# Mixture-of-experts stage of a decoder step: entries of one expert and up to 64 of its tokens with plain fp32 weights, in place of groups of 128 slots with split weights

## The diff under test

The unit of work becomes an *entry*: one expert and up to 64 of the tokens that chose it. The router writes a plan of entries (up to 26, in the order of the experts), with each token's place in each expert's list. For an entry all 12 pieces of its expert are loaded, and nothing is split:

- A piece of any matrix has rows of 8 KB in memory: w1 and w3 are read as `(p k) n`, so partition p takes four neighbouring rows. There are 12 slots, the four `w_raw` and eight more in the memory that the split parts had. SP waits for `free`, which PE counts up when it has used a piece.
- The matmuls are plain fp32 with 64 tokens as stationary operand. Two matmuls side by side make the two halves of the output columns, one into PSUM partitions 0 to 63, the other into 64 to 127.
- A gather has 128 rows of 4 KB (each token row as two half rows). The ids and the next entry's 0/1 matrix are made at the head of the loop body; the transposes of the next entry and of the hidden rows stand ahead of the ninth piece.
- The give-back has 6 units of four fp32r matmuls, two row halves of 64 side by side, with an add of 1024 columns each.
- `phase_out` loads the first entry's 12 pieces: four as before, eight as PE ends its last four pieces of `w_out`. The cast of the first pieces on ACT during the router is gone. The router's tables on DVE are made for 16 experts and 26 entries.

The core of the diff:

```diff
-def expert_piece(sp, m, io, e0, n):
-
-    mat, e = ORDER[n % CHUNKS // 4]
-    c = n % 4
-    src = {"w1": io["expert_w1"], "w3": io["expert_w3"], "w2": io["expert_w2"]}[mat][0, bass.ds(e0 + e, 1)]
+CHUNKS = 12
+
+def expert_piece(sp, m, io, e, n):
+
+    mat, c = ("w1", "w3", "w2")[n // 4], n % 4
+    src = {"w1": io["expert_w1"], "w3": io["expert_w3"], "w2": io["expert_w2"]}[mat][0, bass.ds(e, 1)]
     if mat == "w2":
-        part, dst = src[:, c * P:(c + 1) * P, :].rearrange("e p n -> p (e n)"), view(m.ring[n % RING][:], (1, D))
+        part = src[:, c * P:(c + 1) * P, :].rearrange("e p n -> p (e n)")
     else:
-        part, dst = src[:, c * 512:(c + 1) * 512, :].rearrange("e (k p) n -> p (e k) n", p=P), m.ring[n % RING][:]
-    sp.dma_start(dst, part).then_inc(m.ex_landed[n % RING], 16)
+        part = src[:, c * 512:(c + 1) * 512, :].rearrange("e (p k) n -> p (e k n)", p=P)
+    sp.dma_start(view(m.expert_slots[n][:], (1, D)), part).then_inc(m.ex_landed[n], 16)
...
             for n in range(RING):
                 sp.wait_ge(z.low, 4 * NCH - 3 + n)
                 expert_piece(sp, m, io, 0, n)
+            for q in range(4):
+                sp.wait_ge(z.used, 4 * NCH + 1 + q)
+                for n in (RING + 2 * q, RING + 2 * q + 1):
+                    expert_piece(sp, m, io, 0, n)
...
+            with pe.Fori(0, count(pe)) as w:
+                pe.wait_ge(x_ready, w * 2 + 2)
+                for n in range(CHUNKS):
...
+                    if n == 8:
+                        pe.wait_ge(added, w * UNITS + UNITS)
+                        pe.wait_ge(x_in, w * 16 + 32)
+                        turn_x()
+                        pe.wait_ge(gated, w + 1)
+                        for b in range(2):
+                            mm = pe.transpose(B[:, 0, b * P:(b + 1) * P], hid[:, b * P:(b + 1) * P], I)
+                        mm.then_inc(h_turned, 1)
+                        pe.wait_ge(h_ready, w + 1)
+                    pe.wait_ge(landed[n], w * 16 + 16)
+                    if mat < 2:
                         for j in range(4):
...
+                            for fh in range(2):
+                                mm = pe.matmul(A[fh * HALF:fh * HALF + HALF, mat, :256], XT[:, c % 2, j, c // 2, :],
+                                               ring[n][:, j, fh * 256:fh * 256 + 256], start=(c == 0 and j == 0), stop=(c == 3 and j == 3))
+                    else:
+                        for b in range(2):
+                            for fh in range(2):
+                                mm = pe.matmul(Y[fh * HALF:fh * HALF + HALF, b, :], hT[:, c % 2, c // 2, :],
+                                               ring[n][:, 2 * b + fh, :], start=(c == 0), stop=(c == 3))
+                    mm.then_inc(free, 1)
```

More of the change, by code:

```diff
@@ L50 @@
 NPCH = IN_W // PCH
+HALF = 64
+NEXP = 16
+ENTRIES = 26
 def bucket(dist):
@@ L2128, in phase_route @@
[L2128 to L2131, removed]
+        lgle = sb("rt_logits", [P, 15, 4])
+        lg, le = lgle[:, :3, :], lgle[:, 3:, :]
@@ L2252, in _ @@
[L2252 to L2261, removed]
@@ L2508, in _ @@
+            entries = count(pe)
+            pe.wait_ge(y_low, entries * 2 + 2)
+            pe.wait_ge(DT_ready, entries + 1)
+            pe.wait_ge(x_ready, entries * 2 + 2)
+            for u in range(UNITS):
+                if u >= 2:
+                    pe.wait_ge(last_added, u - 1)
+                give_back(u).then_inc(last_back, 1)
         @block.scalar
         def _(act):
-            act.sem_inc(free, RING)
-            def split(w, n):
-                act.wait_ge(free, w * CHUNKS + (n + 1))
-                act.wait_ge(landed[n % RING], w * (CHUNKS // RING * 16) + (n // RING + 1) * 16)
-                split_high(act.copy, high[n % RING][:], ring[n % RING][:]).then_inc(w_high, 1)
@@ new lines, in _ @@
+            act.sem_inc(DT_ready, 1)
+            with act.Fori(0, count(act)) as w:
+                act.wait_ge(free, w * CHUNKS + 4)
+                act.activation(s1[:], A[:, 0, :256], ACT.Silu).then_inc(silu, 1)
+                act.wait_ge(back, w * UNITS + UNITS)
+                act.wait_ge(DT_next, w + 1)
+                act.copy(DT[:].bitcast(F32R), DTn[:]).then_inc(DT_ready, 1)
+                act.wait_ge(h_turned, w + 1)
+                act.copy(view(hT[:, 0, 0, :], (1, 256)), B[:, 0, :256]).then_inc(h_ready, 1)
+                act.wait_ge(free, w * CHUNKS + CHUNKS)
+                for b in range(2):
+                    split_high(act.copy, yh[:, b, :], Y[:, b, :]).then_inc(y_high, 1)
@@ L2615, in _ @@
-            for n in range(12):
-                dve.wait_ge(last_back, n + 1)
-                add_back(n, (A if n % 4 < 2 else B)[:, n % 2, :], last_added)
+                dve.wait_ge(D_turned, w + 1)
+                dve.tensor_copy(gsl[:], A[:, 1, 511:512]).then_inc(g_ready, 1)
+                dve.wait_ge(DT_ready, w + 1)
+                dve.tensor_copy(DTn[:, :T], A[:, 1, :T]).then_inc(DT_next, 1)
+                places(w + 1)
+                take_ids(w + 1)
+                for u in range(UNITS):
+                    dve.wait_ge(back, w * UNITS + (u + 1))
+                    add_back(u, added)
@@ new lines, in _ @@
+                dve.wait_ge(silu, w + 1)
+                dve.wait_ge(free, w * CHUNKS + 8)
+                dve.scalar_tensor_tensor(out=hid[:], in0=A[:, 1, :256], scalar=gsl[:], in1=s1[:], op0=ALU.mult, op1=ALU.mult).then_inc(gated, 1)
+                take_x(w + 1)
+                for b in range(2):
+                    dve.wait_ge(y_high, w * 2 + (b + 1))
+                    split_low(dve, ysb[:, b, :], Y[:, b, :], yh[:, b, :]).then_inc(y_low, 1)
+            for u in range(UNITS):
+                dve.wait_ge(last_back, u + 1)
+                add_back(u, last_added)
@@ L2691, in weights_memory @@
 def weights_memory(nc, m, scope):
-    sb = lambda n: scope.enter_context(nc.sbuf_tensor(n, [P, 4, 512], F32, side="right"))
-    m.ring, m.high, m.low = ([sb(f"{n}{i}") for i in range(RING)] for n in ("w_raw", "w_high", "w_low"))
+    sb = lambda s, n: s.enter_context(nc.sbuf_tensor(n, [P, 4, 512], F32, side="right"))
+    m.ring = [sb(scope, f"w_raw{i}") for i in range(RING)]
+    with ExitStack() as s:
+        m.high, m.low = zip(*((sb(s, f"w_high{i}"), sb(s, f"w_low{i}")) for i in range(RING)))
+    m.expert_slots = m.ring + [sb(scope, f"expert_slot{i}") for i in range(RING, CHUNKS)]
 def decoder_step(nc, io):
```

463 lines of the change are left out of this document (160 added, 303 removed).

## What the kernel has to compute

```python
D_MODEL = 2048; MOE_GROUPS = 4; EXPERTS_PER_GROUP = 4; INNER_TOP_K = 2; D_EXPERT = 512

def hier_moe(h, lp):                      # h: RMS-normed rows, 320 x 2048
    g_logits = x @ router_group_w + router_group_b
    g_star, g_prob = argmax(g_logits), max(softmax(g_logits))
    e_logits = those of group g_star: x @ router_expert_w + router_expert_b
    top_v, top_i = top_k(e_logits, 2)
    gate = g_prob * softmax(top_v), zero for all other experts of the 16
    hid = silu(x @ expert_w1[e]) * (x @ expert_w3[e])      # 2048 -> 512, per expert
    y = sum over e of (hid * gate[e]) @ expert_w2[e]       # 512 -> 2048
```

## Baseline

| | us |
|---|---|
| Three executions | 1847.62, 1847.01, 1842.51 (median 1847.01) |
| Span of the profiled execution | 1848.2 |
| First expert-weight matmul starts | 1229.68 |
| Last expert-weight matmul ends | 1830.04 |

### Profiler output for the unedited kernel

How to read it: one execution, slowest core, us unless ns; L and a number is a source line. 1 busy time by engine, 2 the same in 40 slices (tenths; PEclk the granted TensorE clock), 3 DMA queues, 4 the chain that set the end, 5 groups by cost and what they waited for, 6 DMA issues and landing times. The chain is left out here.

```text
span 1848.2 us, 28212 instructions
## 1 busy us (share of the span) xinstructions
PE 1548.8 (84%) x9312; PEld 1224.3 (66%) x9312; DVE 1154.3 (62%) x1673; ACT 831.7 (45%) x1079; POOL 255.0 (14%) x350
## 2 busy tenths in 40 slices
PE   3899999989968988877414599759999999999997
PEld 2799998555547765554302477547887787788786
DVE  4243342564323656656797734467899789889788
ACT  4132231343424634433202423435776677677575
POOL 0100002443110025654420000010000000000000
PEclk9999999999965769989657699869999999999999
DMA  5844458999633548996100563149999999999996
GB/s 161 227 145 132 144 143 147 176 160 150 91 80 62 212 85 187 212 206 166 22 0 4 160 228 127 66 153 324 354 358 319 336 367 325 346 376 331 324 366 251
DMA packets 325268, 370.73 MB, mean 201 GB/s; under 512 B 193829, under 2 KB 227906, under 8 KB 314834
## 3 DMA queue, kind: packets, MB, share of 16 engines
q1 hardware_dynamic: 309506, 326.66, 58.4%
q0 software_dynamic: 14544, 43.01, 10.3%
q10 hardware_dynamic: 1152, 0.26, 0.1%
HBM read 361.79 MB, written 19.47 MB: 206 GB/s over the span
## 5 line engine op out<-in xcount | busy, mean ns | idle before, releaser
L154 DVE TENSOR_TENSOR w_low<-w_raw,w_high 128x2048 fp32r<-128x2048 f32 x212 | 484.7, 2290 | 115.6 <-ACT w_high L150 115.0
L150 ACT CAST w_high<-w_raw 128x2048 fp32r<-128x2048 f32 x212 | 405.3, 1916 | 196.0 <-PE ex_A L161 98.0
L159 PE MATMUL ex_A<-w_high,ex_XT_high 128*128 128x512 f32 x512 | 204.5, 399 | 0.0
L160 PE MATMUL ex_A<-w_low,ex_XT_high 128*128 128x512 f32 x512 | 203.0, 397 | 0.0
L161 PE MATMUL ex_A<-w_high,ex_XT 128*128 128x512 f32 x512 | 202.8, 396 | 0.0
L159 PE MATMUL proj_acc<-w_in_high,hT_high 128*128 128x296 f32 x448 | 135.2, 302 | 14.0 <-DVE w_in_low L154 14.0
L450 POOL DMA_DIRECT2D cmp_pages<-in_cache_kv_cmp x128 | 87.6, 688 | 384.1 <-issue 384.1
L160 PE MATMUL proj_acc<-w_in_low,hT_high 128*128 128x296 f32 x448 | 135.1, 302 | 0.0
L161 PE MATMUL proj_acc<-w_in_high,hT_low 128*128 128x296 f32 x448 | 134.8, 301 | 0.0
L573 PE MATMUL cmp_zps<-cmp_xT,cmp_w1s 128*128 128x512 f32 (+1 forms) x288 | 119.4, 570 | 10.3 <-DVE cmp_xT L627 6.7
L154 DVE TENSOR_TENSOR w_in_low<-w_in_slot,w_in_high 128x1184 fp32r<-128x1184 f32 x56 | 76.5, 1390 | 80.2 <-ACT w_in_high L150 80.2
(11 more groups left out here) (526 smaller groups left out, 2819.4 us busy)
## 6 DMA issues: line engine op xcount, KB each, us to landing
w_raw<-in_expert_w SPq DMA_DIRECT2D x196, 1024.0 KB, 5.3
w_in_slot<-in_w_in SPq DMA_DIRECT2D x56, 592.0 KB, 4.9
cmp_pages<-in_cache_kv_cmp POOLq DMA_DIRECT2D x128, 128.0 KB, 7.7
cmp_pages<-in_cache_kv_cmp SPq DMA_DIRECT2D x128, 128.0 KB, 6.6
w_raw<-in_w_out SPq DMA_DIRECT2D x16, 1024.0 KB, 7.0
sel_k_rows<-in_cache_kv_sel POOLq DMA_DIRECT2D x64, 128.0 KB
sel_k_rows<-in_cache_kv_sel SPq DMA_DIRECT2D x64, 128.0 KB, 3.7
sel_v_rows<-in_cache_kv_sel SPq DMA_DIRECT2D x64, 128.0 KB, 3.6
```

What stands on the lines that cost most here:

```text
L150: return copy(high.bitcast(F32R), x)
L154: return dve.tensor_tensor(low.bitcast(F32R), x, high, ALU.subtract)
L159: pe.matmul(out, r(a_high), r(b_high), start=start, stop=False)
L160: pe.matmul(out, r(a_high), r(b_low), start=False, stop=False)
```

## Timing with the edit

The kernel now needs 5.3% less time.

The changed kernel takes 1748.02 us in the median of four executions (1745.75 to 1754.61) against 1844.76 us for the kernel before, run beside it. The ratio is 0.9473, with a 95% interval of 0.9449 to 0.9497. The forecast was 1755 us.

What follows compares the result with a forecast made beforehand. PE bounded the kernel before; after the change transfers would, at 31.2 us an entry. 1230 + 479.4 + 20 + 6 = 1735.4, PE's last piece to 1737, tail 17: 1754, forecast 1755 us, range 1730 to 1815.

Steps and rivals of the forecast that it cites:

- The transfers' sum: Expert stage: 1230 + 479.4 for 192 pieces + 20 for 16 gathers + 6 us gives 1735.4, at 0.42 MB/us.
- Rival B: Loop transfers don't quicken: 1866 us at the loop's mean of 343 GB/s, 1802 at 383; chance 0.06.
- The transfers set the pace: Expert loop: transfers need 31.2 us for an entry, PE 28.6, so PE has 2.6 us of slack for each.
- the signs that I named for "right": Loop: DMA share about 1, over 400 GB/s, PE waiting for pieces, SP rarely waiting, entries 31 us apart, clock 1.00.
- PE's sum: PE's work for one entry: 28.6 us, or 31.3 with the give-back in sequence.
- The row halves: Give-back matmuls on PE: 2.7 us for an entry if row halves run side by side, 5.5 if not; 2.7 taken.
- rival A: PE sets the loop's pace through clock falls: 32.0 us for each entry (34.7), 1788 us (1833); chance 0.18.
- The start: Before the loop: first weight matmul at about 1226.5 us, against 1229.68 before; first slot free at 1230.
- The router's chain: DVE's router work ahead of the expert stage, about 14 us: counted as +2.5 us (0 to 5).
- The tail: From the last weight matmul to the end of the span: 17 us taken, against 18.2 before.
- The eight early loads: Issued as PE ends `w_out`, 1150 to 1175 us: cost nothing, or up to 5 us at the start without cover.
- Rival C: Loop: waits for landings keep PE's clock down; 1903 us with three falls an entry, 2179 at half clock; chance 0.07.

Runs made afterwards that it cites:

- the pairs: Changed kernel with the six give-back units in three pairs, ahead of pieces 1, 3 and 5, instead of singly: 1748.68 us, ratio 0.9478 to the kernel before.

## Review

### Why the prediction was right, and where not

**The transfers' sum** carried the forecast, and it held almost to the microsecond: from the first free slot to the last landing 505.4 us forecast (1230 to 1735.4), and about 505.9 measured (1224.97 to the last piece's matmuls at 1730.84). The sum has 16 gathers in the loop, the trace 17: the last entry fetches rows for one that does not exist, 1.2 us. The rate of 0.42 MB/us from the two short stretches in the earlier trace rows is the rate of the whole loop. Rival B is refuted with it: the loop's 343 GB/s was the rate of single pieces. The Trainium skill's page "DMA: Bandwidth & Descriptors" (Where 436 GB/s comes from) has the HBM side bind at about 358 GB/s; 420 here does not agree. The Trainium skill's page "HBM Reference" (Specifications (TRN2)) gives about 425 for a core that streams alone. The 420 here is close to that.

**"The transfers set the pace" was wrong.** I compared 31.2 us with 28.6 us for an entry and let the larger be the period. The period is PE's 29.95 us, entries are not 31 us apart, SP waited 341 us, and PE hardly waited for pieces before the last entries: three of the signs that I named for "right" did not come. The step that failed treats twelve slots as room for unevenness alone. They are also credit: a path that is 1.26 us an entry slower lags 16 x 1.26 = 20 us more at the end than the 7.5 of the first pieces, and the slots hold some 28. The run with six slots showed the credit used up and PE waiting in each entry. The total came out since the transfers' sum does not ask who sets the beat. That PE's path did not end later is luck: waiting makes its last two entries some 2.2 us longer, so a beat longer by some 0.14 us would have made its path the longer one.

**PE's sum** was 1.35 us low for an entry. The eight w1 and w3 pieces take 14.9 us, not 14.2 (1.88 for each that stands alone), and a give-back unit 0.66 us, not 0.46 (6 x 0.20 = 1.2): the switch between the two kinds of matmul costs some 0.2 us for a unit, which the pairs halved. The gate, the ids and the transposes take 3.6 us, not 2.8. Against these 2.7 us stand the 1 us at the loop's head, which did not come, and a wait ahead of w2 of 0.46 us, not 0.75. The row halves do run side by side: within a pair of units two records took 0.23 us. So rival A came nearly true without its mechanism: at the granted clock of 1.00, PE's path ends 2 us ahead of the transfers'.

**The start** was 5 us early against the forecast, 1221.4 for 1226.5. The gather landed 4.6 us after its issue, not 8. The router's chain cost 1.3 us (1207.06 - 1187.65 = 19.4 from the stores of the h rows to DVE's first step, 18.1 before) and not 2.5. From DVE's first step to the gather's issue it took 4.6 us (1207.06 to 1211.61) for 8.3 before, which the sum left as it was. Against all this, this execution came to the stores 2.4 us later than the one before. The first slot came free at 1224.97, not 1230: this is most of the 7 us between forecast and median. In the second profiled execution of the changed kernel it came free at 1230.25, with the stores 5.1 us later (1192.74) and the same 19.4 us of the router behind them; so much lies in the spread ahead of the stage. **The tail** is 15.0 us, not 17. **The eight early loads** cost nothing that shows.

**Rival C** did not come. PE had almost no waits, and the clock stayed at 1.00 from 1230 us to the end of the loop. In the run with less PE work, stretches at the lower level came with waits for landings, but for a small part of the time: the mean clock was 0.91 to 1.00 in windows of 60 to 100 us. The Trainium skill's page "TensorE: Matmul & The Clock Gate" (HAM oscillation — how this bites in real kernels) has waits for DMA send the clock down for every tile of a kernel with few rows. The trace of that run agrees for some entries only.

**What made the gain.** PE needs 2.50 us for a piece in the mean, for 3.13 before, since two matmuls side by side make the two halves of a piece's output columns for 64 tokens in 1.88 us; the transfers can follow since they queue and have rows of 8 KB (rows of 2 KB take back some 25 us). Plain weights at full width in the kernel before cost 118 us.

### What to carry to other kernels

When two paths are within a few per cent of each other, work out both from start to end, and count the ring's slots as credit for the slower one; which engine sets the beat and which path sets the end can differ. Look at the time from issue to landing along the loop: if it grows, the transfers are the slower path, even while PE does not wait for them. An experiment that lightens one path and shows no gain proves little before the other path and both have been lightened too.

### What the runs showed of the hardware beside that

- Two matmuls in different column halves run at the same time even if they are not neighbours: with two for one half ahead of two for the other, 16 of 512 columns took 7.14 us (7.09 with halves side by side). With four ahead of four, 8 of 256 columns took 2.79 us for 1.88, and 16 in a row 4.63 for 3.60: the loss comes once, not with each eight.
- A DMA share near 1 says little about the rate: 0.95 went with 343 GB/s, 0.97 with 368, 1.01 with 420 and 1.04 with 398.
- In the profiles of the runs with entries the first slot came free anywhere from 1217.4 to 1230.3 us, with the same work ahead of it but for half a piece in two runs, and a slower first piece or fewer early loads in two others. The stage behind it was 522.8 and 521.9 us in the two runs of the changed kernel, and 5.1 of the 5.3 us between their first free slots are there at the stores ahead of the router: between these two the spread arises ahead of the stage.
